# Attention of a hybrid decoder block: two later steps and one later chain in the compressed branch

## The chip, the cores and the metric

The kernel runs on one core of a Trainium2 chip. The metric is device time in microseconds of one execution. An execution under the profiler gives a trace; its span runs from the first to the last instruction, and its own time is a little longer. Engines are named as in the trace: PE is TensorE's matmuls, PEld its weight loads, DVE VectorE, ACT ScalarE, POOL GpSimd, SP SyncE.

## The reference, cut to what matters

One decoder layer over 1024 tokens of width 1024, in float32. The normed input is projected and feeds two token mixers. DSA picks the 256 best keys per query with a small indexer and attends to them. NSA (8 heads of 64, 2 key/value heads) adds three gated branches: a window of 512, the 8 best blocks of 64, and the compressed branch, which this change is about:

```python
kc = compress_tokens(k_cmp, ...)           # 63 compressed keys per kv head
vc = compress_tokens(v_cmp, ...)
p_cmp = masked_softmax(einsum('bshgd,bnhd->bshgn', qg, kc) * scale, cmp_mask)
o_cmp = einsum('bshgn,bnhd->bshgd', p_cmp, vc)
p_slc = einsum('bshn,nj->bshj', p_cmp.sum(axis=3), overlap)   # picks the blocks
o = g[0] * o_cmp + g[1] * o_slc + g[2] * o_win
```

Both mixers' outputs are merged by sigmoid gates, projected and added to the residual; a SwiGLU FFN and a last norm follow.

## The kernel before, in words

The work is written out by hand for each engine, in an order that is fixed when the program is built. Engines meet only through semaphores. The attention stage is a loop over steps `u` (lines from 1850 on for TensorE, 2420 on for VectorE, 1440 on for ScalarE, 1190 on for GpSimd). Each step holds one unit of `units`: one head of one branch of one tile of 128 queries. Units 0 to 63 are DSA (8 tiles of 8 heads). From `ND` = 64 on, each tile i has 8 window units and then 8 units of the selected blocks, so tile i takes steps 64 + 16 i to 79 + 16 i. Tile i has i + 1 tiles of keys (in the window at most 5), so the first tiles' units are short.

At step u TensorE computes the scores of unit u (L1772, L1773), then matmuls of values with probabilities that have been transposed (L1883), then transposes of the probabilities of units some three steps back (L1669), then, where it is their step, the compressed branch's work and the transposes of the row factors of a finished tile (`row_factors_wide`). VectorE adds the bias to the scores and takes the maximum (L2360), ScalarE takes the exponential (L1481), and the two share the copies of transposed probabilities out of PSUM (L1491, L2450).

The compressed branch of a tile is a chain with a step number for each link, counted from the tile's start step. `cmp_tile(u, stage)` says which tile has this stage at step u; the start step was `ND + 16 * i - 8` for all tiles, that is one half tile ahead of the tile's own units. The links are:

- stages 0 and 1: TensorE's scores of the tile's queries against the compressed keys (L1922), which wait for the DMA of the tile's queries (`load_q`, L844)
- `C_BIAS` (1 and 2): VectorE adds the mask (L2298, L2299); `C_MAX` (2): VectorE's maximum (L2303) and GpSimd's subtraction (L1207)
- `C_EXP` (4): ScalarE's exponential (L1500); `C_SUM` (5), `C_RECIP` (6): VectorE's sum and reciprocal, then GpSimd's two products, the second into `c_s` (L1212, L1213)
- `C_TURN`: TensorE transposes `c_s` (four transposes, L1669); one step later ScalarE copies them to `c_pT` (L1459)
- `C_OUT`: TensorE's matmuls of `c_pT` with the compressed values (eight, L1935); one step later VectorE copies the result to `ya` (L2391), to which GpSimd adds the other branches
- `C_RANK` (10 to 12): VectorE ranks the blocks for tiles 4 to 7, and GpSimd spreads the ranks to a bias

Transposes, compressed scores, outputs and row factors rotate through three PSUM banks in the order of the list `groups6`; a group waits until the group three places ahead of it has been copied out. Window and block units of the first tiles need few keys, so there each step is short, and the chain of links is long against it.

Ahead of the attention stage SP's queue loads the keys of window and blocks (`kT`, 16 transfers) and behind them the queries of tile 0. After the attention stage SP waits for the last tile's output copy and ranks (L897) and then loads the gates for the merge.

Of the kernel before, what the change touches and what calls it, by code (L numbers as in the profile page):

```python
# [48 lines left out]
def hybrid_block(nc, A, out, scratch):  # L49
# [443 lines left out]
    ND = len(units)  # L493
# [49 lines left out]
    M_AT = [len(units) + T_LAG, len(units) + O_LAG, len(units) + Y_LAG + 1]  # L543


    C_BIAS, C_MAX, C_EXP, C_SUM, C_RECIP, C_TURN, C_RANK, C_OUT = 1, 2, 4, 5, 6, 8, 10, 9

    def at(u):
        return units[u] if 0 <= u < len(units) else (None, None, None)
# [1 line left out]
    def cmp_tile(u, stage):  # L551

        for i in range(NT):
            if u - stage == ND + 16 * i - 8:
                return i
        return None

# [19 lines left out]
    for u in range(1, len(units), 2):  # L577
        a, i, h = units[u]
# [11 lines left out]
    for u in range(STEPS6):  # L590
        groups6 += [("p", j, 0) for j in jobs_at[u]]
        if u == CH_AT:
            groups6.append(("ch", 0, 0))
        if u == CK_AT:
            groups6.append(("ck", 0, 0))
        for key, g, stage in (("cs", 0, 0), ("cs", 1, 1), ("cp", 0, C_TURN), ("co", 0, C_OUT)):
            if cmp_tile(u, stage) is not None:
                groups6.append((key, cmp_tile(u, stage), g))
        if group_of(u, O_LAG):
            opened.append(group_of(u, O_LAG))  # L600
        if tile_of(u, O_LAG):
            groups6.append(("r", *tile_of(u, O_LAG)))
# [462 lines left out]
    def _(pool):  # L1065
# [126 lines left out]
        for u in range(STEPS6):  # L1192
# [9 lines left out]
            if u == MASKS_AT:  # L1202
                block_masks()
            i = cmp_tile(u, C_MAX)
            if i is not None:
                pool.wait_ge(cm_done, i + 1)
# [1584 lines left out]
```

## Time and profile before

| | us |
|---|---|
| median of 3 runs | 1623.87 (1621.24 to 1624.72) |
| profiled execution, its own time | 1621.62 |
| its span | 1618.8 |
| TensorE busy (share of the span) | 1573.3 (97%) |
| VectorE busy | 1153.6 (71%) |
| ScalarE busy | 650.4 (40%) |
| GpSimd busy | 637.5 (39%) |
| mean granted TensorE clock | 0.992 |

Busy times overlap, since the engines work side by side. The granted clock is a share of full speed: 1.00 is 2.4 GHz and 0.50 is 1.2 GHz. In the trace a row of the timeline gives start, length, engine, line, output and inputs, and in brackets the idle time of the engine before it with what ended that idle time. A matmul's end is modelled: its shown length contains a pipeline delay under which the next matmul already runs. In this execution the attention stage lies between about 424 and 789 us, and tile 0's first window unit starts at 542.16.

### The profile page before, as it was taken

To read this page: it belongs to the slowest core of one execution; us is meant where nothing else is said; L and a number is where in the kernel's file an instruction comes from. 1 tells how busy PE (TensorE), PEld (TensorE's weight loads), DVE (VectorE), ACT (ScalarE), POOL (GpSimd) and SP (SyncE) were. 2 spreads that over 40 slices of the span, in tenths; PEclk is the share of its full clock that TensorE was granted. 3 is DMA by queue.
4 is the path that set the end of the run, shared out by engine and by line. 5 is a ranking of instruction groups with operands and counts; after the bars stand their busy time and mean duration, and the time that the engine had idled before them with its cause. 6 is when DMAs were issued, how large, how long until landed. Compare 5 with 4: busy or idle time off the path is not lost.

```text
span 1618.8 us, 24584 instructions
## 1 busy us (share of the span) xinstructions
PE 1573.3 (97%) x9008; PEld 1328.9 (82%) x9008; DVE 1153.6 (71%) x2021; ACT 650.4 (40%) x1269; POOL 637.5 (39%) x442
## 2 busy tenths in 40 slices
PE   6999999999999989999999999999999999999997
PEld 5898888888798878898888887888888888888885
DVE  5745889999555667787675167666777776678978
ACT  5543322121565667766421144322223232344445
POOL 4233664221340144433221217444544544445454
PEclk9999999999999999999999999999999999999998
DMA  7032546321515010010254342333333335474433
GB/s 228 16 93 68 128 113 167 105 85 66 138 66 131 15 53 28 15 40 28 71 167 133 107 162 66 98 98 98 98 98 98 98 104 175 166 271 151 157 109 123
DMA packets 173303, 171.10 MB, mean 106 GB/s; under 512 B 25856, under 2 KB 126208, under 8 KB 173184
## 3 DMA queue, kind: packets, MB, share of 16 engines
q1 hardware_dynamic: 172896, 169.01, 34.5%
q8 instruction: 72, 1.18, 0.3%
q10 hardware_dynamic: 288, 0.52, 0.1%
q14 instruction: 47, 0.39, 0.1%
HBM read 122.04 MB, written 47.45 MB: 105 GB/s over the span
## 4 chain that ended last, share of the span: by engine, by line
PE 57%; DVE 1%; POOL 1%; DMA 0%; issue 0%; ACT 0%; SPq 0%; DVEq 0%; ACTq 0%
PE psA L1662 10%; PE psA L1664 10%; PE psA L1663 10%; PE psT L1664 6%; PE psT L1663 6%; PE psT L1662 6%; PE psT L1669 3%; PE psT L1883 3%; PE psA L1772 1%; PE psA L1773 1%; DMA s<-scratch_gates 0%; DVE merged L2418 0%; POOL h L1267 0%; POOL h L1265 0%; PE psT L1935 0%
## 5 line engine op out<-in xcount | busy, mean ns | idle before, releaser
L447 POOL TENSOR_TENSOR w_lo<-w_raw,w_hi 128x1024 fp32r<-128x1024 f32 (+2 forms) x52 | 120.3, 2315 | 257.8 <-ACT w_hi L442 257.5
L1258 POOL TENSOR_TENSOR w_lo<-w_sum,w_hi 128x1024 fp32r<-128x1024 f32 x44 | 115.4, 2625 | 119.5 <-ACT w_hi L1544 119.5
L1481 ACT ACTIVATE s<-s,nmax 128x640 f32<-128x640 f32 (+7 forms) x192 | 144.0, 752 | 29.6 <-DVE nmax L2360 27.9
L1282 POOL TENSOR_TENSOR w_lo<-act_raw,w_hi 128x512 fp32r<-128x512 f32 x77 | 107.4, 1396 | 104.7 <-ACT w_hi L1572 104.7
L1669 PE MATMUL psT<-ident,s 128*128 128x128 f32 x816 | 120.8, 278 | 0.8 <-ACT s L1481 0.8
L442 ACT CAST w_hi<-w_raw 128x1024 fp32r<-128x1024 f32 (+2 forms) x52 | 52.6, 1015 | 141.9 <-PE psA L1664 81.5
L1669 PEld LDWEIGHTS psT<-ident,s 128*128 128x128 f32 x816 | 94.4, 141 | 17.2 <-issue 7.9
L2450 DVE COPY pT<-psT 128x512 f32<-128x512 f32 (+1 forms) x116 | 69.7, 601 | 53.7 <-PE psT L1669 53.5
L2581 DVE TENSOR_TENSOR w_lo<-wd,w_hi 128x512 fp32r<-128x512 f32 x77 | 90.4, 1177 | 23.9 <-ACT w_hi L1579 23.6
L1572 ACT CAST w_hi<-act_raw 128x512 fp32r<-128x512 f32 x77 | 47.9, 622 | 123.3 <-PE psT L1664 66.4
L2250 DVE TENSOR_SCALAR_CACHE_REDUCE equal<-score,bit_try 128x512 f32<-128x512 f32 (+2 forms) x93 | 93.8, 1008 | 0.0
L2537 DVE TENSOR_TENSOR act<-gate,act 128x512 f32<-128x512 f32 x33 | 67.3, 2039 | 37.0 <-ACT gate L1583 37.0
L1544 ACT CAST w_hi<-w_sum 128x1024 fp32r<-128x1024 f32 x44 | 46.3, 1054 | 113.8 <-DVE w_sum L2523 58.4
L1491 ACT COPY pT<-psT 128x512 f32<-128x512 f32 (+1 forms) x116 | 63.8, 550 | 67.9 <-PE psT L1669 67.2
L1662 PE MATMUL psT<-xTh,w_hi 128*128 128x512 f32 x224 | 87.9, 392 | 1.8 <-DVE score L2192 1.8
L1663 PE MATMUL psT<-xTl,w_hi 128*128 128x512 f32 x224 | 87.9, 392 | 0.0
L1664 PE MATMUL psT<-xTh,w_lo 128*128 128x512 f32 x224 | 87.7, 392 | 0.0
L1662 PE MATMUL psA<-xTh,w_hi 128*128 128x512 f32 x224 | 87.4, 390 | 0.0
L1664 PE MATMUL psA<-xTh,w_lo 128*128 128x512 f32 x224 | 87.2, 389 | 0.0
L1663 PE MATMUL psA<-xTl,w_hi 128*128 128x512 f32 x224 | 87.1, 389 | 0.0
L2250 DVE TENSOR_SCALAR_CACHE_REDUCE above<-score,bit_try 128x384 f32<-128x384 f32 (+2 forms) x93 | 81.5, 877 | 1.1
L1662 PE MATMUL psA<-T_hi,w_hi 128*128 128x512 f32 x176 | 68.8, 391 | 1.7 <-DVE T_lo L2627 1.7
(380 smaller groups left out, 4673.7 us busy)
## 6 DMA issues: line engine op xcount, KB each, us to landing
act_raw<-scratch_act SPq DMA_DIRECT2D x77, 256.0 KB, 3.1
w_raw<-in_w_in_dram SPq DMA_DIRECT2D x24, 512.0 KB, 4.0
scratch_act<-act SPq DMA_DIRECT2D x33, 256.0 KB, 2.1
scratch_act<-act_sum SPq DMA_DIRECT2D x33, 256.0 KB, 2.1
wd<-in_w_down_dram SPq DMA_DIRECT2D x33, 256.0 KB, 3.1
scratch_gates<-gate_out SPq DMA_DIRECT2D x32, 256.0 KB, 3.1
gates<-scratch_gates SPq DMA_DIRECT2D x30, 256.0 KB, 4.1
a<-in_w_gate_dram SPq DMA_DIRECT2D x22, 256.0 KB, 3.2
```

The costliest lines, as they stand in the source:

```text
L447: nc.gpsimd.tensor_tensor(lo, raw, hi.bitcast(F32), ALU.subtract).then_inc(self.lo_done, 1)
L1258: nc.gpsimd.tensor_tensor(lo2[n % RING][:], block_of(n)[:], hi2[n % RING][:].bitcast(F32), ALU.subtract)\
L1282: nc.gpsimd.tensor_tensor(lo2[slot][:, 0:512], act_raw[n % 6][:], hi2[slot][:, 0:512].bitcast(F32), ALU.subtract)\
L1481: a_.activation(s_sb[v % SR][:, 0:n], s_sb[v % SR][:, 0:n], ACT.Exp, scale=-1.0, bias=nmax[:, BR[a], i, h:h + 1], accum_out=psum_p[:, BR[a ...
L1662: pe.matmul(ps, ah, bh, start=first, stop=False)
L1663: pe.matmul(ps, ah, bl, start=False, stop=False)
L1664: mm = pe.matmul(ps, al, bh, start=False, stop=last)
L1669: mm = pe.transpose(bank[:, P * n:P * (n + 1)], src, ident[:])
L2250: counted.append(signal(v_.tensor_scalar((tk_gt, tk_eq)[k % 2][:, 0:P * (TK[k] + 1)], score_of(TK[k]), threshold, None, ALU.is_ge, ALU.add ...
L2450: v_.tensor_copy(pT[j % PT][:, 0:w], psT[:, g6["p", j, 0] % 3, 0:w]).then_inc(t_dve, 1)
L2537: v_.tensor_tensor(cu[b][:], cg[b][:], cu[b][:], ALU.mult).then_inc(prod_done, 1)
L2581: v_.tensor_tensor(lo2[slot][:, 512:1024], wd_of(D_FROM[q])[:, k, :], hi2[slot][:, 512:1024].bitcast(F32), ALU.subtract).then_inc(dl_done, 1)
```

## The change

Two stage numbers grow: `C_TURN` from 8 to 10 and `C_OUT` from 9 to 12, for every tile. The start step of the first tile's chain becomes `ND - 5` in place of `ND - 8`, so that all its links come three steps later (its transposes five, its outputs six). The other tiles start as before. The copies by ScalarE and VectorE follow their matmuls, one step behind. The work, the buffers and the semaphores are the same; the order of instructions on the engines and the order of `groups6` change.

```diff
-    C_BIAS, C_MAX, C_EXP, C_SUM, C_RECIP, C_TURN, C_RANK, C_OUT = 1, 2, 4, 5, 6, 8, 10, 9
+    C_BIAS, C_MAX, C_EXP, C_SUM, C_RECIP, C_TURN, C_RANK, C_OUT = 1, 2, 4, 5, 6, 10, 10, 12
...
     def cmp_tile(u, stage):
 
         for i in range(NT):
-            if u - stage == ND + 16 * i - 8:
+            if u - stage == ND + 16 * i - (5 if i == 0 else 8):
                 return i
         return None
```

## Rows read from the trace of the kernel before

**Rows 1.** Page, part 1: busy us, share of the span, instructions of each engine.

```profile
PE 1573.3 (97%) x9008; PEld 1328.9 (82%) x9008; DVE 1153.6 (71%) x2021; ACT 650.4 (40%) x1269; POOL 637.5 (39%) x442
```

**Rows 2.** Whom TensorE's matmuls waited for, 420-790 us: total us, times, longest.

```profile
PE psT L1669 <- POOL row_factors_wide L1232: 3.0, 2, 1.7
PE psT L1669 <- POOL c_s L1213: 2.6, 3, 1.1
PE psT L1883 <- DVE pT L2450: 2.4, 7, 0.7
PE psT L1922 <- DMA q<-scratch_q_nsa: 2.0, 1, 2.0
...
PE psT L1935 <- ACT c_pT L1459: 0.6, 2, 0.3
```

**Rows 3.** The same for TensorE's weight loads (PEld).

```profile
PEld psT L1669 <- POOL c_s L1213: 3.5, 3, 1.4
...
PEld psT L1922 <- DMA q<-scratch_q_nsa: 2.3, 1, 2.3
...
PEld psT L1935 <- ACT c_pT L1459: 1.4, 3, 0.6
```

**Rows 4.** Windows: length, busy us (PE, PEld, DVE, ACT, POOL), clock, DMA share, GB/s.

```profile
556.00:575.00 19.00, 14.91 (x110) 11.88 (x110) 10.82 (x48) 11.12 (x42) 6.40 (x6) 0.82 0.09 29
566.00:568.00 2.00, 1.86 (x11) 0.88 (x10) 1.11 (x8) 1.09 (x5) 1.24 (x2) 0.50 0.57 186
665.00:695.00 30.00, 30.00 (x314) 27.35 (x314) 23.42 (x63) 19.83 (x45) 12.91 (x20) 1.00 0.06 19
```

**Rows 5.** Timeline, tile 0's queries: start us, us, engine, what [idle before, releaser].

```profile
522.13 1.09 PE L1669 MATMUL psT<-ident,s 128*128 128x128 f32 x8
...
525.25 0.66 PE L1922 MATMUL psT<-k_cmp,q 128*128 128x128 f32 x4 [2.02 <-DMA q<-scratch_q_nsa]
```

**Rows 6.** Timeline of tile 0's transposes and outputs and of their copies.

```profile
547.09 0.60 PE L1669 MATMUL psT<-ident,c_s 128*128 128x128 f32 x4
...
547.45 0.30 PE L1772 MATMUL psA<-kT_win,q 128*128 128x128 f32 x1
...
547.73 0.59 ACT L1459 COPY c_pT<-psT 128x512 f32<-128x512 f32 x1 [0.29 <-PE psT L1669]
...
548.60 1.06 PE L1935 MATMUL psT<-c_pT,v_cmp 128*128 128x128 f32 x8
...
549.41 0.31 PE L1772 MATMUL psA<-kT_win,q 128*128 128x128 f32 x1
...
549.69 0.69 DVE L2391 COPY ya<-psT 128x512 f32<-128x512 f32 x1
```

**Rows 7.** Timeline of tile 1: row factors, then the compressed branch's steps.

```profile
564.57 0.66 PE L1669 MATMUL psT<-ident,row_factors_wide 128*128 128x128 f32 x4 [1.74 <-POOL row_factors_wide L1232]
...
567.80 1.04 POOL L1213 TENSOR_TENSOR c_s<-c_p,nsa_gate 128x512 f32<-128x512 f32 x1
...
568.90 1.11 PE L1669 MATMUL psT<-ident,c_s 128*128 128x128 f32 x4 [1.04 <-POOL c_s L1213]
...
570.69 2.08 PE L1935 MATMUL psT<-c_pT,v_cmp 128*128 128x128 f32 x8 [0.25 <-ACT c_pT L1459]
```

**Rows 8.** Timeline of tile 2: transposes and outputs on TensorE.

```profile
590.13 0.65 PE L1669 MATMUL psT<-ident,c_s 128*128 128x128 f32 x4 [1.10 <-POOL c_s L1213]
...
591.46 1.16 PE L1935 MATMUL psT<-c_pT,v_cmp 128*128 128x128 f32 x8 [0.33 <-ACT c_pT L1459]
```

**Rows 9.** Timeline of tile 3: transposes on TensorE.

```profile
611.81 0.66 PE L1669 MATMUL psT<-ident,c_s 128*128 128x128 f32 x4 [0.45 <-POOL c_s L1213]
```

**Rows 10.** Timeline of the gates' loads and of their first use.

```profile
751.48 1.76 SPq L901 DMA_DIRECT2D gates<-scratch_gates  x4
...
785.91 0.68 DVE L2413 TENSOR_TENSOR ma<-psA,gates 128x512 f32<-128x512 f32 x1
```

## The prediction

> **What bounds the kernel now.** I read the page's busy table first. TensorE is busy 97% of the span [rows 1], so the reader should ask where the other 3% sits, and whether this change touches any of it. The list of who waited for whom, for TensorE inside the attention stage, answers that [rows 2]. Only a handful of waits remain, and three of them belong to the compressed branch. The scores against the compressed keys wait once for the queries' DMA, 2.0 us. The transposes of the probabilities wait for GpSimd's `c_s` three times, 2.6 us. The output matmuls wait for ScalarE's `c_pT`, 0.6 us. Together that is 5.2 us. The table of windows then says where it matters. Between 665 and 695 us TensorE is busy for the whole 30.00 us. Between 556 and 575 us, where the query tiles have one or two key tiles and every unit is short, it is busy 14.91 of 19 us, and its granted clock is 0.82 on average [rows 4]. Between 566 and 568 us it is 0.50, the 1.2 GHz level, against 1.00 (2.4 GHz) in the dense stretch [rows 4]. So (1 - 0.82) x 19 / 0.5 = 6.8 us of that stretch ran at 1.2 GHz. After the thin stretch the work is one dense TensorE stream up to the end, so a microsecond taken off TensorE's waits here should reach the end as a microsecond.
>
> **The change, part by part.** No instruction is added or removed; three groups of steps are moved.
>
> *How much a wait really costs.* Four transposes are shown as 0.60 us, but the next matmul starts 0.36 us after them (547.09 to 547.45) [rows 6]. The shown end overlaps the successor by 0.24 us, so a wait behind such a group costs its shown idle time plus about 0.24. That gives six waits of 5.2 + 6 x 0.24 = 6.6 us. The weight loads' own rows give 2.3 + 3.5 + 1.4 = 7.2 us for the same waits [rows 3]. I take the 6.6 from start times, which lies between, and keep 5.2 and 7.2 as ends. The Trainium skill ("Perfetto Trace Analysis", Identifying the Most-Contended Engine) says that the busy share of matmuls is a poor measure of TensorE's headroom, because they are pipelined, and looks at LDWEIGHTS instead; by that rule the 7.2 would be the sum, and the trace agrees that matmul rows alone show too little.
>
> *First tile's chain three units later.* TensorE starts on tile 0's queries at 525.25, after 2.02 us of idle in which only their DMA was missing [rows 5]. Behind this wait stand, in TensorE's order, the scores of the next DSA unit, and behind those VectorE and ScalarE. After the change two more DSA units with their transposes come first. Eight transposes alone take about 0.9 us of starts (1.09 shown) [rows 5], so those units give over 2 us of cover, and the wait goes: -2.26 us with the overlap. What the chain then meets is the same kind of unit, three later. Its VectorE and GpSimd steps go along, and the transposes come two units further behind GpSimd's result than before, so nothing waits for it.
>
> *Tile 0's transposes and outputs* move from units 64 and 65 to 69 and 71, from the dense end of DSA to the start of the thin stretch. There they give back 0.36 us (547.09 to 547.45) and 0.81 us (548.60 to 549.41), 1.17 us [rows 6]. In the new place TensorE pays the same 1.17 us, but it now has small waits for VectorE's copies of probabilities (2.4 us in 7, over the stage) [rows 2], and the two that follow these steps can be filled. I allow 0.4 us of gain. The moved ScalarE copy (0.59 us) and VectorE copy (0.69 us) [rows 6] are now queued ahead of an exponential and a score reduction that TensorE waits for. If nothing hides them, the 1.28 us come on top and the gain of 0.4 is a loss of about 0.9. The other bound is that all 1.17 us vanish into waits. VectorE, in order, puts this copy ahead of the reductions which lead to GpSimd's row factors, for which TensorE waits up to 1.7 us [rows 2]; this is where a loss would show.
>
> *Transposes two units later, all tiles.* In tile 1 GpSimd starts `c_s` at 567.80 and needs 1.04, so it is done at 568.84; TensorE was ready 1.04 us before 568.90 [rows 7]. Tile 2 waits 1.10 [rows 8] and tile 3 0.45 [rows 9]. The wait disappears if two units' scores and one pair of transposes cover it. Eight small matmuls take 0.81 us from start to start [rows 6], so six take an estimated 0.6 us at full clock and 1.2 at half. Tile 3 is covered, tile 1 is covered at the low clock, and tile 2 has wider scores (three key tiles), which I take as nearly 1 us. I leave 0.3 us uncovered in all. Nothing stands behind these steps that is then late: the next user is ScalarE's copy, now also two units later.
>
> *Outputs three units later, all tiles.* The wait for `c_pT` (0.25 and 0.33) goes [rows 7, 8], because one more unit lies between copy and use. VectorE's copy of the output now stands directly ahead of the step that scales the selected branch, and the three transposing banks are taken in another order: the row factors' group has to wait for the outputs' copy. I cost this at zero in wide tiles, where TensorE has no waits to be lengthened [rows 4]. If the cover is missing it is at most a copy of 0.69 us per tile, 5.5 us in eight.
>
> *Queues it is moved past.* SyncE waits for the last tile's output copy before it loads the gates. They are issued at 751.48 and first used at 785.91 [rows 10]. Three units later is one or two microseconds of these 34, and costs nothing.
>
> **Sum:** -6.6 - 0.4 + 0.3 = -6.7 us; ends -5.2 + 0.9 + 0.3 = -4.0 and -7.2 - 1.2 = -8.4, and with the outputs' copies uncovered in all tiles -6.7 + 5.5 = -1.2, which I count to rival 2. The profiled execution took 1621.62 us (span 1618.8), so in its own terms it would come to 1614.9. It lies 2.25 us under the median of the runs, 1623.87, and I apply the difference to that median: 1617.2 us.
>
> **Rivals.**
> 1. *The low clock does not come* (chance 0.12). The fall stands amid waits, and the change thins them. At the low clock eight output matmuls take 2.08 us, at the high one 1.06 [rows 7, 6]. Of the 6.8 us at the low level about 1.8 passed in the two waits of tile 1 (1.04 and 0.25, with their overlaps) [rows 7]; half of the other 5.0, 2.5 us, would be saved in addition: 1614.7. Against it: the largest wait of the stretch, 1.74 us for the row factors, ends at 564.57, before the fall [rows 7], and it stays. The Trainium skill ("TensorE: Matmul & The Clock Gate", HAM oscillation) describes this: bursts of matmuls parted by waits send the clock back to its low state, and the return is paid each time. The trace agrees that the fall stands among such waits; it does not show which of them decides.
> 2. *The waits come back* (0.18). In the thin stretch VectorE's and GpSimd's chains take over: with TensorE earlier, `c_s`, the row factors and the probability copies are simply late by more. For it: these waits are already there [rows 2]. Against it: the 2.26 us of the query wait lie outside that stretch. If only a sixth of the other 4.4 us is had, 0.7, the time is 1623.87 - 2.26 - 0.7 = 1620.9.
> 3. *Slower: the low clock lasts* (0.06). Place: the stretch from 566 to about 600 us. Work done during t at 1.2 GHz would have taken t/2 at 2.4 GHz, so it costs t/2. It decides beyond 13.4 us of extra low time, where the 6.7 us are used up. Staying low to 600 us means 27 us more and 13.6 us lost: 1623.87 - 6.7 + 13.6 = 1630.8. For it: TensorE's busy share is thin there [rows 4], and the moved groups leave other places of it emptier. Against it: the clock had returned before tile 2, although tile 2 waits as long as tile 1.
> 4. *It does not do what it says* (0.04): the query load lands later or the units between are no cover, since each wait is moved with its step: 1623.9.
>
> **How the numbers follow.** My forecast has 0.60 and its own range 1615 to 1620. About 0.2%, 3.25 us, is what a measurement of this kernel can tell from no change, so faster means below 1620.6. Of the forecast I give 0.56 to faster, all 0.12 of rival 1 and 0.06 of rival 2: 0.74. Slower: rival 3, 0.06. The rest is the same, 0.20. The range, 1614.0 to 1621.8, holds nearly all of the forecast and most of rivals 1 and 2, and leaves out rivals 3 and 4.
>
> **What would show it.** Right: in TensorE's waits the rows for the queries' DMA, `c_s` and `c_pT` are gone or under 0.4 us together, the dense stretch begins about 6.5 us sooner, and everything after it is shifted by the same amount. Wrong: a new row for VectorE's `ya` or for the row factors above the old 3.0 us; a second low-clock window; or the gates late, TensorE then waiting for the merge after 785 us.

## The result and the profile after

The changed kernel takes 1614.63 us (median of 7 runs, 1611.36 to 1616.93), the one before 1623.87 (7 runs, 1618.55 to 1627.24). The ratio is 0.9943 with a 95% interval of 0.9926 to 0.9961: 9.2 us less, between 6.3 and 12.0. The prediction was 1617.2, within 1614.0 to 1621.8: the measured time lies 2.6 us under it and 0.6 us inside the lower end. Timed again beside the last of the experiments below, the ratio was 0.9945 [0.9931, 0.9959].

The profiled execution took 1614.37 us, its span is 1612.6. The page's first part, which answers to [rows 1], shows TensorE 4.6 us less busy for the same number of matmuls; some of them ran faster, with a mean granted clock of 0.995 against 0.992:

```profile
PE 1568.7 (97%) x9008; PEld 1326.2 (82%) x9008; DVE 1154.0 (72%) x2021; ACT 649.4 (40%) x1269; POOL 637.4 (40%) x442
```

Whom TensorE's matmuls waited for in the changed kernel, 420 to 790 us (total us, times, longest), against [rows 2]:

```profile
PE psT L1669 <- POOL row_factors_wide L1232: 3.0, 2, 1.7
PE psT L1883 <- DVE pT L2450: 1.7, 4, 0.7
PE psT L1669 <- DVE pT L2450: 1.4, 1, 1.4
PE psA L1772 <- DMA q<-scratch_q_dsa: 1.0, 1, 1.0
```

The rows for the queries of NSA, for `c_s` and for `c_pT` are gone. The row factors' 3.0 us stand as they did. The third row is new: one wait of 1.4 us. The fourth stands at 441.49 us, ahead of the marks used below, and belongs to DSA.

TensorE's timeline of the changed kernel (start us, length, instruction, idle before in brackets) where tile 0's scores, tile 0's transposes and outputs, and tiles 1 and 2 now stand, against [rows 5 to 8]:

```profile
525.51 0.64 PE L1922 MATMUL psT<-k_cmp,q 128*128 128x128 f32 x4
...
550.08 0.63 PE L1669 MATMUL psT<-ident,c_s 128*128 128x128 f32 x4
...
551.76 1.13 PE L1935 MATMUL psT<-c_pT,v_cmp 128*128 128x128 f32 x8
...
559.72 0.66 PE L1669 MATMUL psT<-ident,row_factors_wide 128*128 128x128 f32 x4 [1.74 <-POOL row_factors_wide L1232]
...
564.25 0.60 PE L1669 MATMUL psT<-ident,c_s 128*128 128x128 f32 x4
...
566.34 1.06 PE L1935 MATMUL psT<-c_pT,v_cmp 128*128 128x128 f32 x8
...
583.59 0.60 PE L1669 MATMUL psT<-ident,c_s 128*128 128x128 f32 x4
...
586.34 1.06 PE L1935 MATMUL psT<-c_pT,v_cmp 128*128 128x128 f32 x8
```

None of these rows of the compressed branch has a bracket any more; the only bracket left is that of the row factors. (Elsewhere, at 593.38 us, tile 3's compressed scores wait 0.19 us for a copy of ScalarE's.) Windows of the changed kernel (length, busy us of PE, PEld, DVE, ACT and POOL, granted clock, DMA share, GB/s), against [rows 4]:

```profile
556.00:575.00 19.00, 15.86 (x136) 13.35 (x138) 13.22 (x53) 13.06 (x46) 8.93 (x8) 0.91 0.08 30
575.00:592.00 17.00, 15.76 (x141) 13.81 (x139) 11.35 (x39) 11.51 (x34) 7.97 (x8) 0.90 0.32 94
...
562.00:564.00 2.00, 2.00 (x14) 1.67 (x12) 0.54 (x3) 1.16 (x5) 1.92 (x3) 0.50 0.73 266
578.00:580.00 2.00, 2.00 (x12) 2.00 (x11) 1.33 (x5) 1.05 (x6) 0.00 (x0) 0.50 0.00 0
```

The thin stretch now has two falls to 1.2 GHz in place of one: (1 - 0.91) x 19 / 0.5 + (1 - 0.90) x 17 / 0.5 = 6.8 us at the low level, as much as before.

**Where the time went.** Marks that both traces have are the starts of the transposes of row factors, three groups per query tile. The table counts them from the mark of DSA tile 3 on, which removes what happened earlier in an execution, and says by how many us each comes sooner than in the kernel before. Its first entry comes from these rows, two of the kernel before and two of the changed one:

```profile
465.01 0.60 PE L1669 MATMUL psT<-ident,row_factors_wide 128*128 128x128 f32 x4
...
538.18 0.60 PE L1669 MATMUL psT<-ident,row_factors_wide 128*128 128x128 f32 x4
```

```profile
462.59 0.60 PE L1669 MATMUL psT<-ident,row_factors_wide 128*128 128x128 f32 x4
...
533.46 0.60 PE L1669 MATMUL psT<-ident,row_factors_wide 128*128 128x128 f32 x4
```

538.18 - 465.01 = 73.17 and 533.46 - 462.59 = 70.87, a difference of 2.30. "Again" is the second profile of the changed kernel; the other columns are experiments of the next section.

| mark, and what lies ahead of it | changed | again | e1 | e2 | e3 | e10 |
|---|---|---|---|---|---|---|
| DSA tile 6 (query wait) | 2.30 | 2.27 | 2.30 | -1.70 | 2.27 | 2.28 |
| DSA tile 7 (tile 0's outputs, out) | 3.04 | 3.01 | 0.49 | -1.69 | 3.01 | 3.02 |
| window, tile 0 (tile 0's outputs, in) | 2.43 | 2.39 | 0.43 | -1.76 | 4.30 | 4.30 |
| blocks, tile 0 (tile 1's chain) | 5.44 | 5.39 | 0.43 | 1.25 | 6.01 | 6.01 |
| blocks, tile 1 (tile 2's chain) | 5.91 | 7.14 | 0.43 | 3.00 | 8.02 | 8.02 |
| blocks, tile 2 (tile 3's chain) | 6.86 | 8.08 | 0.43 | 3.92 | 8.95 | 8.95 |
| blocks, tile 3 (tile 4's chain) | 5.33 | 6.55 | 0.44 | 2.40 | 7.42 | 8.99 |
| window, tile 4 | 6.28 | 7.51 | 0.42 | 3.35 | 8.37 | 10.46 |
| blocks, tile 7 | 6.96 | 8.20 | 0.41 | 4.06 | 9.09 | 11.14 |
| end of the wait for the merge | 6.84 | 8.24 | 1.19 | 4.88 | 9.32 | 12.14 |

Tile 0's transposes stand ahead of the mark of DSA tile 7 in both kernels (550.08 and 550.54 in the changed one); only its outputs moved behind it. The last row is the matmul that waits for VectorE's `merged` (L2418). From the first DSA score to this matmul the stage took 383.84 us before (423.79 to 807.63), 376.82 in the changed kernel and 375.77 in its second profile.

### The profile page after: what moved, and what is told of

Its sections match the earlier page's. It is cut to its first block, busy times and chain, and to the rows that moved or that the text cites. A ratio compares the mean times of both kernels' runs of the same rounds, so it can differ in the third digit from the quotient of the medians.

```text
span 1612.6 us, 24584 instructions
## 1 busy us (share of the span) xinstructions
PE 1568.7 (97%) x9008; PEld 1326.2 (82%) x9008; DVE 1154.0 (72%) x2021; ACT 649.4 (40%) x1269; POOL 637.4 (40%) x442
## 4 chain that ended last, share of the span: by engine, by line
PE 85%; DMA 6%; DVE 4%; issue 2%; POOL 2%; SPq 1%; ACT 1%; DVEq 0%; POOLq 0%; ACTq 0%
PE psA L1662 13%; PE psA L1664 13%; PE psA L1663 13%; PE psT L1664 9%; PE psT L1662 9%; PE psT L1663 9%; PE psT L1669 7%; PE psT L1883 5%; DMA wd<-in_w_down_dram 4%; PE psA L1772 3%; PE psA L1773 3%; PE psT L1898 1%; DMA w_raw<-in_w_in_dram 1%; DMA q<-scratch_q_dsa 1%; PE psT L1772 1%
```

## The experiments

"Stage" is this length, from the first DSA score to the end of the wait for the merge, in one profile of each kernel. Ratios are against the kernel before on the same chip. Each kernel was timed in 5 to 12 runs.

**e1, the first tile alone**: the kernel before with tile 0's chain three units later, all stage numbers as they were.

```diff
-            if u - stage == ND + 16 * i - 8:
+            if u - stage == ND + 16 * i - (5 if i == 0 else 8):
```

> Only the first tile's chain is three units later; transposes and outputs keep their old stage numbers (8 and 9). Theory (the gain is the sum of TensorE's waits taken away): the wait for the queries' DMA (2.0 us) is gone, the three waits for c_s (2.6 us) and those for c_pT (0.6) stay; from the first DSA score to the end of the wait for the merge the stage takes 383.84 - 2.4 = 381.4 us, and the whole time is 2.4 us (0.15%) under before. Rival (the gain is time at the low clock that the thinned stretch no longer spends): stage as before within 0.5 us unless the low time between 556 and 592 us, 6.8 us before, is shorter, and then by half the difference.

Ratio 0.9995 [0.998, 1.0011], 1625.38 us; stage 383.4, where the theory had 381.4. The query wait went, 2.30 us, and 1.81 of them came back before the next mark (first two rows of the table). TensorE's waits of e1 and its row for tile 0's transposes show why:

```profile
PE psT L1669 <- POOL c_s L1213: 4.1, 4, 1.5
```

```profile
550.44 0.66 PE L1669 MATMUL psT<-ident,c_s 128*128 128x128 f32 x4 [1.46 <-POOL c_s L1213]
```

Tile 0's transposes, still at stage 8, had been in the dense end of DSA with a long lead. Three units later they stand where units are short, and wait 1.5 us for `c_s` like those of tiles 1 to 3. So the later start is worth its 2.3 us only together with the later transposes.

**e2, the later steps alone**: the kernel before with the stage numbers 10 and 12, the first chain where it was.

```diff
-    C_BIAS, C_MAX, C_EXP, C_SUM, C_RECIP, C_TURN, C_RANK, C_OUT = 1, 2, 4, 5, 6, 8, 10, 9
+    C_BIAS, C_MAX, C_EXP, C_SUM, C_RECIP, C_TURN, C_RANK, C_OUT = 1, 2, 4, 5, 6, 10, 10, 12
```

> Only the later transposes (10) and outputs (12); the first tile's chain starts where it did. Theory: the query wait of 2.0 us stays, the waits for c_s and c_pT go; stage 383.84 - 4.6 = 379.2 us, time 4.6 us (0.28%) under before, and the two parts of the change add up to the 7.0 us that the stage lost with both. The wait of 1.4 us for VectorE's copy at the row factors of tile 3's blocks, which the changed kernel shows, appears here too, since it comes from the outputs standing in the ring of banks ahead of the row factors. Rival (the parts help each other through the clock): less than 3 us here, with the low time unchanged or longer.

Ratio 0.9966 [0.9953, 0.998], 1620.52 us; stage 378.5, 5.3 less than before. Its waits:

```profile
PE psT L1669 <- POOL row_factors_wide L1232: 3.0, 2, 1.7
PE psT L1922 <- DMA q<-scratch_q_nsa: 2.1, 1, 2.1
...
PE psT L1669 <- DVE pT L2450: 1.4, 1, 1.4
```

The query wait stays (at this mark e2 is even 1.70 us behind, by a fall of the clock at 520 to 528 us), `c_s` and `c_pT` are gone, and the new 1.4 us is there: it belongs to the later outputs. The two parts do not add up to the whole, as had been expected. Alone, the steps give 5.3 us of stage and the chain 0.4; the whole change gives 7.0 to 8.1. With the fall of 1.70 us taken out, e2 is 5.76 ahead at the last row factors (blocks, tile 7) and e1 0.41; the second profile of the changed kernel, with as much low clock in the thin stretch as e2, is 8.20 ahead. The missing 2.0 us are about what e1 lost again (1.81).

**e3, row factors first**: the changed kernel with one block of GpSimd's step moved, so that the row factors of a finished tile come ahead of the compressed branch's subtraction and products instead of behind them.

```diff
             if u == MASKS_AT:
                 block_masks()
+            if tile_of(u, R_LAG):
+                ...
+                    nc.gpsimd.tensor_tensor(r_wide[:], r, gate, ALU.mult).then_inc(wide_done, 1)
             i = cmp_tile(u, C_MAX)
...
```

> The changed kernel, with GpSimd's row factors taken ahead of its subtraction of the maximum in the same step. Theory: the two largest waits left on TensorE in the thin stretch (row factors, 1.74 and 1.24 us) end when VectorE's reciprocals are done, over 2 us sooner, and go: -3.0 - 0.5 = -3.5 us on the stage (376.8 to 373.3). If these waits are also what lets the clock fall, the low time (two stretches of 3.4 us) goes as well and the stage comes to about 371. Rival (GpSimd's chain only takes over): the subtraction is late by the 1.04 us of the factors, c_s by as much, and the stage stays within 1 us of 376.8.

Ratio 0.9929 [0.9911, 0.9947], 1615.03 us; stage 374.0, less gain than the theory's 373.3 or, with the clock, 371. The 3.0 us of the row factors went, but at the mark of the blocks of tile 2 e3 is only 2.1 us ahead of the changed kernel's first profile and 0.9 ahead of its second. The rest came back as other waits:

```profile
PE psT L1883 <- DVE pT L2450: 3.9, 6, 1.1
PE psT L1669 <- DVE pT L2450: 1.4, 1, 1.4
PE psT L1669 <- POOL c_s L1226: 0.9, 1, 0.9
```

VectorE's copies of probabilities had been hidden behind the row factors' wait and now show themselves, with 2.2 us more in all; `c_s` adds 0.9. This is what rival 2 had described, for a wait that the change had left alone. And the low clock of the thin stretch was absent. Windows of e3:

```profile
552.00:568.00 16.00, 12.95 (x117) 10.99 (x117) 10.77 (x48) 11.70 (x44) 6.40 (x6) 1.00 0.10 34
568.00:584.00 16.00, 14.22 (x132) 12.05 (x132) 12.50 (x44) 11.57 (x37) 7.51 (x7) 1.00 0.28 77
```

**e4 and e6, the waits filled**: the changed kernel with matmuls of the identity with itself ahead of the row factors of the window of tiles 0 and 1, into the bank that the row factors overwrite. e4 has 24 and 16, e6 has 7 and 5.

```diff
+                bank = group(("r", a, i))
+                for _ in range({("win", 0): 24, ("win", 1): 16}.get((a, i), 0)):
+                    pe.matmul(bank[:, 0:P], ident[:], ident[:], start=True, stop=True)
...
```

> The changed kernel, with 24 and 16 matmuls of the identity with itself put in TensorE's order where it waits for the row factors of tiles 0 and 1 (written to the bank that the row factors overwrite; about 1.3 and 0.9 us at 0.056 us each). No wait is shortened by it. If the clock falls because TensorE idles there, the low time of 6.8 us goes or halves, and the stage is up to 2.5 us shorter than 376.8; if these waits do not decide the clock, the low time stays and the stage is 0 to 0.5 us longer.

> The changed kernel with 7 and 5 matmuls of the identity with itself, ahead of the row factors of the window of tiles 0 and 1, in the bank that the row factors overwrite. One such matmul is two instructions of 0.11 us, so they take an estimated 1.5 and 1.1 us, no more than the waits for the row factors they stand in (1.7 and 1.2). Theory (the low clock in the thin stretch follows these waits): no row of the stretch 556 to 592 us below full clock, and the stage loses half of the 6.8 us spent at the low level and gets the filled waits' remainder, 373.5 to 375.5 us against 376.8. Rival (the low clock follows the thinness of the whole stretch): a low level stays, and the stage stays within 376.5 to 377.5.

e4: ratio 0.9961 [0.9947, 0.9974], 1620.27 us, stage 384.3. The filling was over-sized: each matmul is two instructions, and 48 and 32 of them took 5.57 and 3.73 us for waits of 1.74 and 1.24, so its total does not price the clock (its granted clock was 1.00 from 556 to 592 us). e6 has the right size. Its timeline shows the fill and, right behind it, row factors without a bracket:

```profile
557.85 1.78 PE L1941 MATMUL psT<-ident 128*128 128x128 f32 x14
559.74 0.66 PE L1669 MATMUL psT<-ident,row_factors_wide 128*128 128x128 f32 x4
...
576.02 1.28 PE L1941 MATMUL psT<-ident 128*128 128x128 f32 x10
577.42 0.66 PE L1669 MATMUL psT<-ident,row_factors_wide 128*128 128x128 f32 x4
```

And its windows have the clock at full:

```profile
552.00:568.00 16.00, 14.27 (x128) 12.27 (x128) 10.46 (x47) 11.02 (x41) 6.36 (x6) 1.00 0.11 34
568.00:584.00 16.00, 15.16 (x142) 12.70 (x142) 12.96 (x47) 11.53 (x36) 8.58 (x8) 1.00 0.26 75
```

e6: ratio 0.9943 [0.9928, 0.9958], 1615.57 us, stage 374.7. So the theory holds: the low clock follows these two waits and not the thinness of the stretch. The fill also adds matmuls to the stretch; e3, which adds none, is at full clock too. At full clock another wait shows, that of tile 1's transposes in e6:

```profile
564.08 0.66 PE L1669 MATMUL psT<-ident,c_s 128*128 128x128 f32 x4 [0.85 <-POOL c_s L1213]
```

At the mark of the blocks of tile 2 e6 is 1.4 us ahead of the changed kernel's first profile, which has 6.8 us at the low level, and 0.2 ahead of its second, which has 3.4. From the mark of DSA tile 3 to these transposes of tile 1 e6 takes 101.48 us, the second profile of the changed kernel 101.71 with a low clock and without this wait.

**e5 and e7, outputs past the row factors**: outputs at stage 14, so that in the ring of three banks they stand behind the row factors of the preceding tile's blocks (behind those, and not the window's as one of the expectations says; in e7 636.19 and 640.33 us for tile 4). e7 does this to the changed kernel, e5 to e3.

```diff
-    C_BIAS, C_MAX, C_EXP, C_SUM, C_RECIP, C_TURN, C_RANK, C_OUT = 1, 2, 4, 5, 6, 10, 10, 12
+    C_BIAS, C_MAX, C_EXP, C_SUM, C_RECIP, C_TURN, C_RANK, C_OUT = 1, 2, 4, 5, 6, 10, 10, 14
```

> The changed kernel with the outputs at stage 14 in place of 12, and nothing else. If the wait of 1.40 us for VectorE's copy at tile 4 is a wait of the bank ring, it goes and the stage comes to 375.4 us against 376.8 in the changed kernel. If VectorE is simply late there, TensorE's next instruction that needs it waits for as long, and the stage stays at 376.8. In the first tiles the outputs come two more units later, where nothing waits for them, so I expect no other difference.

> The changed kernel with GpSimd's row factors ahead of its subtraction (as in the run before) and the outputs at stage 14 in place of 12, so that in the three-bank ring they stand behind the row factors of the window and no longer ahead of them. Theory (the 1.40 us that tile 4's row factors waited for VectorE's copy is a wait of the bank ring): that wait goes, and the attention stage, 374.0 us with the row factors first alone and 376.8 in the changed kernel, comes to 372.5; the time is some 4 us under the changed kernel's, 1610.5. Rival (VectorE is late at tile 4 whatever stands in the ring, because its two ranking steps take 3.2 us): another TensorE instruction waits there for VectorE, and the stage stays at 374.

e7: ratio 0.9957 [0.9943, 0.997], 1617.98 us, stage 376.8. e5: 0.9957 [0.9941, 0.9973], 1618.66 us, stage 376.4 against 374.0 in e3. e7 came out as the second of its two cases. e5 missed both: 376.4 is neither 372.5 nor 374 (0.6 of its 2.4 us passed ahead of DSA tile 3, which the edit does not touch). In e7 the 1.4 us are gone from tile 4, and these stand in their place (its waits):

```profile
PE psA L1772 <- DVE nmax L2360: 0.9, 1, 0.9
...
PE psT L1935 <- DVE ytmp L2380: 0.7, 1, 0.7
```

By tile 4's window mark e7 is level with the second profile of the changed kernel (190.97 against 190.93 us from the mark of DSA tile 3); from there it loses about 0.3 us per wide tile, 0.8 by the merge. The ring only decided which TensorE instruction met a VectorE that was late anyway.

**e9, the weight split five units later**: why VectorE is late at tile 4. In the changed kernel two of its ranking steps on 128x32 take 2.08 and 1.08 us, and both end with an instruction of GpSimd. Timelines of the changed kernel, VectorE and then GpSimd:

```profile
633.34 2.08 DVE L2329 TENSOR_TENSOR blk_equal<-blk_score,blk_top 128x32 f32<-128x32 f32 x1
635.34 1.08 DVE L2330 TENSOR_TENSOR blk_below<-blk_score,blk_top 128x32 f32<-128x32 f32 x1
...
637.81 0.69 DVE L2450 COPY pT<-psT 128x512 f32<-128x512 f32 x1
```

```profile
633.00 2.37 POOL L447 TENSOR_TENSOR w_lo<-w_raw,w_hi 128x1024 fp32r<-128x1024 f32 x1
635.32 1.05 POOL L1232 TENSOR_TENSOR row_factors_wide<-psum_r,nsa_gate 128x512 f32<-128x512 f32 x1
```

633.34 + 2.08 = 635.42 and 633.00 + 2.37 = 635.37; 636.42 and 636.37. The copy at 637.81 is the one that TensorE's row factors (638.64) wait for. The kernel before has the same hold-up, but there the outputs do not stand ahead of the row factors, which do not wait (646.39); two waits for VectorE's maximum follow, the first at 647.21. VectorE's and TensorE's timelines of the kernel before:

```profile
643.17 1.50 DVE L2329 TENSOR_TENSOR blk_equal<-blk_score,blk_top 128x32 f32<-128x32 f32 x1
644.60 1.08 DVE L2330 TENSOR_TENSOR blk_below<-blk_score,blk_top 128x32 f32<-128x32 f32 x1
...
647.21 0.39 PE L1772 MATMUL psA<-kT_win,q 128*128 128x256 f32 x1 [0.23 <-DVE nmax L2360]
```

The edit moves the split (one of an output weight tile, with ScalarE's part of it) away:

```diff
-    W2_AT = [ND + 64, ND + 72, len(units) + 2]
+    W2_AT = [ND + 69, ND + 72, len(units) + 2]
```

> The changed kernel with the first split of an output weight tile (ScalarE 1.04 us, GpSimd 2.37 us) five units later, so that GpSimd's part no longer lies beside VectorE's ranking of tile 4. Theory (VectorE's ranking steps on 128x32 took 2.08 and 1.08 us only because GpSimd's instruction ran beside them and both ended together): the first takes 0.18 us as in tiles 5 to 7, the second 0.18 or, beside GpSimd's row factors, up to 1.05; the wait of 1.40 us for VectorE's copy goes or is under 0.3, and the stage comes to 375.4 to 375.7 us against 376.8. Rival (tile 4's steps are long for a reason of their own, such as a first execution): 2.08 and 1.08 and the wait stay, stage 376.8.

Ratio 0.9953 [0.9938, 0.9968], 1616.32 us; stage 375.5. The ranking steps became short, as the theory said, though the first took 0.75 us, beside the row factors, and the second 0.18. VectorE's and GpSimd's timelines of e9:

```profile
633.73 0.75 DVE L2329 TENSOR_TENSOR blk_equal<-blk_score,blk_top 128x32 f32<-128x32 f32 x1
634.40 0.18 DVE L2330 TENSOR_TENSOR blk_below<-blk_score,blk_top 128x32 f32<-128x32 f32 x1
```

```profile
633.40 1.03 POOL L1232 TENSOR_TENSOR row_factors_wide<-psum_r,nsa_gate 128x512 f32<-128x512 f32 x1
...
639.51 2.39 POOL L447 TENSOR_TENSOR w_lo<-w_raw,w_hi 128x1024 fp32r<-128x1024 f32 x1
641.84 1.29 POOL L1243 TENSOR_TENSOR ya<-ya,ytmp 128x512 f32<-128x512 f32 x1
```

Again the ends agree (634.48 and 634.43), now after 0.75 us. The wait of 1.4 us went. But the split now stands ahead of GpSimd's sum into `ya`, ScalarE sat 3.00 us for that sum at its cast (643.17), its exponentials were late behind it, and TensorE waited 1.65 us for a copy of ScalarE's:

```profile
646.98 0.41 PE L1669 MATMUL psT<-ident,s 128*128 128x128 f32 x2 [1.65 <-ACT pT L1491]
```

Between 648 and 650 us the clock was 0.50. At the mark of the blocks of tile 3 e9 was 1.5 us ahead of the changed kernel's second profile, at the next mark 1.2 behind it. So the stage of 375.5 us lies where the theory had it by luck: the gain came as expected and was lost again one tile later, and the changed kernel's own two profiles have 376.8 and 375.8.

**e10, the split five units earlier**, where GpSimd is idle, in the kernel with the row factors first (e3).

```diff
-    W2_AT = [ND + 64, ND + 72, len(units) + 2]
+    W2_AT = [ND + 59, ND + 72, len(units) + 2]
```

> The kernel with the row factors first, and the first split of an output weight tile five units earlier instead of five later, where GpSimd has been idle for 5.2 us (620.66 to 625.84 us in the run with the row factors first). Theory (VectorE's ranking of tile 4 is held up by GpSimd's split, and the split placed five units later only failed because GpSimd's sum into ya, ScalarE's cast and ScalarE's exponentials were then late): the first ranking step takes at most what is left of GpSimd's row factors, about 1.0 us instead of 2.08, the wait of 1.40 us at tile 4 goes, no wait of over 1 us takes its place behind it, and the stage comes to 372.6 us against 374.0. Rival (this stretch has work in every queue, so that a wait taken away returns within a tile, as it did with the outputs two units later): 373.7 to 374.3.

> The changed kernel as it is, on the same chip as the last one, to compare the two with each other: a stage of 376.8 us, and about 4 us more than the kernel with the row factors first and the split earlier (1.7 us of them for the row factors, 1.0 to 1.5 for the low clock, 1.4 for the split).

e10: ratio 0.9927 [0.9912, 0.9943], 1613.92 us; stage 371.1, 3.0 under e3 where 1.4 were expected. Its GpSimd has the split in the gap, and behind it the same order as before:

```profile
618.88 1.04 POOL L1220 TENSOR_TENSOR c_s<-c_s,c_st 128x512 f32<-128x512 f32 x1 [0.91 <-DVE c_st L2303]
619.88 2.38 POOL L447 TENSOR_TENSOR w_lo<-w_raw,w_hi 128x1024 fp32r<-128x1024 f32 x1
625.09 1.04 POOL L1225 TENSOR_TENSOR c_p<-c_p,c_st 128x512 f32<-128x512 f32 x1 [2.84 <-DVE c_st L2316]
```

The table shows the gain over e3 arise at tile 4 (7.42 to 8.99, then 8.37 to 10.46) and stay at 2.05; most of the rest is a shorter wait for the merge (0.47 us against 1.22). The changed kernel again, on the same chip: ratio 0.9945 [0.9931, 0.9959], 1617.62 us. The means of six runs each, 1614.2 and 1617.9, differ by 3.7 us (4 expected), with a 95% interval of 0.6 to 6.8 from their spread; the two traces' stages differ by 4.7. So e10 is faster than the kernel before and than the changed one. Whether it is faster than e3 by the clock of whole runs was not timed on one chip.

## Why the prediction was right

- **Query wait**: predicted 2.26 us, measured 2.30 (2.27 to 2.30 in all traces with the later chain). The clock stood at full there in both kernels, so this shows plainly that the 2.02 us of idle in the row were not the whole price. The prediction's reason, that "the transposes come two units further behind GpSimd's result than before, so nothing waits for it", names the condition that e1 leaves out: there 1.81 us come back.
- **Tile 0's transposes and outputs**: the outputs crossed the mark of DSA tile 7, which gave 0.74 us ahead of it and cost 0.61 behind it. The net of both moves, 0.13, was predicted as 0.4. No loss showed at the row factors, whose wait is 1.74 us as before.
- **Tiles 1 to 3**: six waits less the query's were 6.6 - 2.26 = 4.3, less 0.3 uncovered, 4.0 us. Measured over their three marks: 6.86 - 2.43 = 4.43. Single tiles don't compare (3.01, 0.47, 0.95), because the falls of the clock stand elsewhere in the two traces. With the 0.24 us per wait that the shown idle time leaves out the sum fits; without it the five other waits would be 5.2 - 2.02 = 3.2. For these waits that is an agreement and no proof, since two profiles of one kernel differ by 1.2 us at the last of the marks. That "tile 1 is covered at the low clock" was right to the letter: at full clock (e3, e4, e5, e6, e10) its transposes wait 0.8 to 0.9 us for `c_s`.
- **Sum**: 6.7 predicted; 6.86 at the start of the dense stretch and 6.84 at the merge in the first profile, which has as much low clock in the thin stretch as the one before. In the second profile, with 3.4 us less of it, 8.08 and 8.24. In the changed kernel the waits for the queries, `c_s` and `c_pT` are gone rather than small, and the merge is as it was (its wait 1.58 us, 1.46 before). The weight loads' 7.2 us, kept as an end, are seven waits (three for `c_pT`) and not the same six.
- **Outputs' later copies**, costed "at zero in wide tiles": this step failed at one tile. Tile 4 lost 1.53 us (6.86 to 5.33), of which 0.95 came back by the next mark (there the kernel before has its two waits for VectorE's maximum, 0.47 us as shown) and the rest by tile 7. The bound of 0.69 us per copy was too low, and it was for the wrong copy: with the outputs in the ring ahead of them, the row factors wait for VectorE's copy of probabilities (637.81), which stood behind the two held-up ranking steps; the outputs' own copy came later (638.95). The reason given, that dense TensorE has no waits to be lengthened, looked at TensorE and not at the queue of VectorE.
- **Rival 1** (the low clock does not come) did not decide. The argument against it, that the row factors' wait stays, was the right one. In the seven traces in which TensorE waits for the row factors (before, the changed kernel twice, e1, e2, e7, e9) there are 3.4 to 6.8 us at the low level between 560 and 584 us; in the five in which that wait was removed or filled (e3, e4, e5, e6, e10) none. The Trainium skill ("TensorE: Matmul & The Clock Gate", HAM oscillation) says that gaps between bursts of matmuls send the clock down; the runs agree and single out which of the gaps it is. The rival's price was over-estimated: 2.5 us for 5.0 at the low level. The two profiles of the changed kernel, with 6.8 and 3.4 us of it, differ by 1.2 us at tile 2's mark, and e6, with none, is only 0.2 ahead of the second, because its tile 1 then waits for `c_s`.
- **Rival 2** is refuted for this change: 6.84 us of 6.6 + 0.4 came through. **Rival 3** too: there was no longer fall. **Rival 4** too: the rows of the three waits are gone.
- **A sign of being wrong came up**: the first profile has "a second low-clock window" (578 to 580 us). It did not mean what the prediction feared, as the two falls together are 6.8 us like the one before, and the second profile has a single one of 3.4.
- **Luck**: the measured 1614.63 us is outside the forecast's own 1615 to 1620 and falls on the 1614.7 of rival 1, whose condition was not met. The mechanism is borne out by the waits and the marks; that the median fell 2.5 us further than the sum, and so to this number, is another matter, taken up next.

The median fell by 9.2 us where the sum had 6.7. What is known of the rest: each run has a mean granted clock, and (1 - clock) x span / 0.5 gives its time at the low level. In the last comparison that is 24.5 us on average in 11 runs of before and 22.1 in the 6 of the changed kernel. At the low level eight output matmuls take 2.08 us in place of 1.06, so half of the difference, 1.2 us, is at most due to it, of 8.9 between the mean spans. The remaining 7.7 us agree with the sum and with the stage's 7.0 to 8.1. In the first pair of profiles the parts around the stage differ as well: before it, the kernel before lost 2.24 us, of which at most 1.7 to a fall at 136 to 144 us (the changed kernel's second profile has that fall too), and after the merge it was 3.06 us shorter. Why it was shorter there, 811.2 us against 813.4 or more in all others, is open.

## What to carry to other kernels

A wait in a list of releasers is worth its shown idle time plus the overlap of the modelled ends (2.02 us shown, 2.27 to 2.30 gained), if the queue that is late gets real cover. Move the consumer by whole units, and move the whole chain with it, since half of a move (e1) gave back four fifths of its gain within one tile. Before a gain is costed as free, read the queues of the engines behind the move as well, since an operation far longer than its twins (2.08 us against 0.18) marks a place where a later arrival can cost. A long instruction of an engine with slack belongs where that engine is idle and nothing in its queue is urgent: five units later (e9) lost what five units earlier (e10) kept, though the two start from different kernels.

## What the runs showed of the hardware

- In these rows a VectorE comparison of two SBUF tensors (128x32) that starts behind a GpSimd instruction is held until that ends: 2.08, 1.08 and 0.75 us instead of 0.18, each ending within 0.05 us of GpSimd's. The Trainium skill ("SBUF — State Buffer", SBUF: two separate sides) states an exclusive lock on a port pair that the two engines share, for a VectorE operation with two SBUF inputs against a GpSimd one that reads SBUF; the traces agree. They add that GpSimd's next instruction (635.32) came ahead of VectorE's next (635.34): two steps of 0.18 us took 3.16 us. The other order shows too. In the kernel before GpSimd's split of 128x1024 at 1024.98 us started 0.12 us behind a VectorE sum of two such tensors (1.22 us, as when alone) and took 3.36 us instead of 2.39.
- A float32 matmul of the 128x128 identity with itself is two instructions in the trace (7 are x14, 24 are x48); 14 of them took 1.78 us, 0.13 each, and 48 took 5.57, 0.12 each.
- The falls of the clock in the thin stretch differ between two executions of one kernel, 6.8 and 3.4 us at the low level. The first fall of the changed kernel cost 0.2 us against e6, where TensorE at full clock waits 0.85 us for `c_s` at that place; the second, in the first profile alone, cost 1.2.
